# Top-k selection of the sample tokens: four sorted segments on 128 partitions and merges, in place of 32 serial rounds on 32 partitions

**Profiler page.** How to read it: one execution, slowest core, us unless ns; L and a number is a source line. 1 busy time by engine, 2 the same in 40 slices (tenths; PEclk the granted TensorE clock), 3 DMA queues, 4 the chain that set the end, 5 groups by cost and what they waited for, 6 DMA issues and landing times.

```text
span 1618.5 us, 27656 instructions
## 1 busy us (share of the span) xinstructions
PE 1443.4 (89%) x10549; PEld 1285.7 (79%) x10549; DVE 1138.1 (70%) x1592; ACT 843.3 (52%) x1254; POOL 358.3 (22%) x388
## 2 busy tenths in 40 slices
PE   6996666679999977988499999999999999999995
PEld 4756332378999977888499999999999999999994
DVE  4139885236655446864478888889888888888883
ACT  2221221334344335543277777777777777777772
POOL 3022200208899940100100110303003030020000
PEclk9998557889999997999699999999999999999998
DMA  7432500833556663426159999999999999999980
GB/s 254 178 104 83 143 1 26 312 118 117 183 222 226 227 237 106 157 87 240 42 209 364 347 379 363 374 359 359 379 354 371 361 371 368 350 377 361 372 348 15
DMA packets 67630, 398.25 MB, mean 246 GB/s; under 512 B 8227, under 2 KB 29795, under 8 KB 39587
## 3 DMA queue, kind: packets, MB, share of 16 engines
q1 hardware_dynamic: 56626, 364.89, 59.7%
q0 software_dynamic: 9088, 29.37, 6.0%
q10 hardware_dynamic: 1776, 2.14, 0.4%
HBM read 379.42 MB, written 16.95 MB: 245 GB/s over the span
## 4 chain that ended last, share of the span: by engine, by line
PE 80%; DVE 11%; ACT 4%; issue 3%; DMA 1%; POOL 0%; POOLq 0%; SPq 0%; ACTq 0%; DVEq 0%
PE ps L968 11%; PE ps L969 10%; PE ps L970 10%; PE ps L521 5%; PE ps L991 5%; PE ps L993 5%; PE ps L992 5%; PE ps L523 5%; PE ps L522 5%; PE ps L509 4%; DVE arena L1553 2%; DVE arena L1552 2%; PE ps L501 2%; DVE ring_lo L1437 1%; PE ps L792 1%
## 5 line engine op out<-in xcount | busy, mean ns | idle before, releaser
L969 PE MATMUL ps<-ring_lo,split 128*128 128x256 f32 x1056 | 298.9, 283 | 0.0
L968 PE MATMUL ps<-split 128*128 128x256 f32 x944 | 269.9, 286 | 1.5 <-DVE split L1871 1.5
L970 PE MATMUL ps<-split 128*128 128x256 f32 x944 | 268.1, 284 | 0.0
L1437 DVE TENSOR_TENSOR ring_lo<-ring,chunk_hi 128x1024 fp32r<-128x1024 f32 x100 | 135.2, 1353 | 154.7 <-ACT chunk_hi L1045 154.4
L1819 DVE TENSOR_TENSOR ring_lo<-ring,split 128x2048 fp32r<-128x2048 f32 x88 | 201.7, 2292 | 45.0 <-ACT split L1296 44.5
L1045 ACT CAST chunk_hi<-ring 128x1024 fp32r<-128x1024 f32 x100 | 104.8, 1049 | 217.1 <-PE ps L523 169.8
L969 PEld LDWEIGHTS ps<-ring_lo,split 128*128 128x128 f32 x1056 | 200.1, 189 | 4.7
L968 PEld LDWEIGHTS ps<-split 128*128 128x128 f32 x944 | 179.9, 191 | 5.8 <-issue 1.9
L523 PE MATMUL ps<-xn_lo,chunk_hi 128*128 128x288 f32 x608 | 183.4, 302 | 0.0
L970 PEld LDWEIGHTS ps<-split 128*128 128x128 f32 x944 | 180.0, 191 | 0.0
L1296 ACT CAST split<-ring 128x2048 fp32r<-128x2048 f32 x88 | 169.1, 1922 | 0.0
(11 more groups left out here) (310 smaller groups left out, 3446.5 us busy)
## 6 DMA issues: line engine op xcount, KB each, us to landing
ring<-wmoe SPq DMA_DIRECT2D x132, 1536.0 KB, 8.8
arena<-wmoe SPq DMA_DIRECT2D x44, 1536.0 KB, 8.6
ring<-wpre SPq DMA_DIRECT2D x41, 1536.0 KB, 7.3
s_b<-arena POOLq DMA_DIRECT2D x8, 640.0 KB, 3.3
arena<-s_b SPq DMA_DIRECT2D x8, 640.0 KB, 3.9
arena<-ck SPq DMA_DIRECT2D x32, 128.0 KB, 3.0
arena<-cv POOLq DMA_DIRECT2D x32, 128.0 KB, 3.1
ring<-ck SPq DMA_DIRECT2D x32, 128.0 KB, 3.5
```

What stands on the lines that cost most here:

```text
L968: mm(o, xg_hi[:, e % 2, k, :], hi[:, c], start=(k == 0), stop=False)
L969: mm(o, xg_hi[:, e % 2, k, :], lo[:, c], start=False, stop=False)
L970: m = mm(o, xg_lo[:, e % 2, k, :], hi[:, c], start=False, stop=(k == KD - 1))
L1437: V.tensor_tensor(ring_lo[:, n % RING, w], ring[:, n % RING, w], chunk_hi[:, c % 2, :], ALU.subtract).then_inc(S["chunk_lo"], 1)
```

**Old kernel.**

| what | value |
|---|---|
| time, median of 3 runs | 1620.38 us (1619.38 to 1622.37) |
| the profiled execution: its time, its span | 1620.28 us, 1618.5 us |
| busy: TensorE, VectorE, ScalarE, GpSimd | 89%, 70%, 52%, 22% |
| chain that ended last: TensorE, VectorE, ScalarE | 80%, 11%, 4% |
| last score sum over the prompt's heads ends | 123.8 us |
| the first 8 sample rounds | 138.5 to 159.4 us |
| TensorE waits for the normed keys (L650) | 16.9 us, until 164.9 us |
| first prompt logits to last prompt values | 167.6 to 267.0 us |

**Computes.**

```python
def indexer_topk(qi, wi, ki, q_pos, ksel):
    s = jnp.einsum('bthd,bsd->bths', qi, ki)
    score = jnp.einsum('bths,bth->bts', jax.nn.relu(s), wi) * INDEX_SCALE
    score = jnp.where(key_pos[None, None, :] <= q_pos[None, :, None], score, -jnp.inf)
    _, idx = lax.top_k(score, ksel)
    return idx

def sparse_attend(q, kg, vg, idx, q_pos):
    ...
    logits = jnp.einsum('btngd,btsnd->btngs', qg, kg) * ATTN_SCALE
    p = jax.nn.softmax(jnp.where(valid, logits, -jnp.inf), axis=-1)
    out = jnp.einsum('btngs,btsnd->btngd', p, vg)
```

**Modification.** The 1056 keys of a sample are cut into four segments of 264 (`SEG`), one per block of 32 partitions; segments 2 and 3 with their signs turned. 33 rounds on 128 partitions x 264 sort each segment completely: one ahead of the prompt's score sums and two in each of their 16 steps. The prompt's second selection moves behind the norm of the keys. Then the best 256 of each pair of segments are taken (`merge_first`), eight bitonic stages sort them (`sort_stage`, two in each of the prompt groups 0 to 3), and the last merge gives the 256th value `least` and the count above it (group 4). Groups 5 to 7 find the keys that equal it, rank them with a scan, and write `sel`. The 8 rounds ahead of the groups and the 3 in each group go.

```diff
@@ -236,6 +236,9 @@
     rq = v(B_RQ, 48)
     rq_p, rq_s = v(B_RQ, NB // 4, 8, 2), v(B_RQ + 32, 4)
     out_s = v(B_OS, 256)
+    seg_w, seg_l = v(B_PB + 2816, SEG), v(B_PB + 2816 + SEG, SEG)
+    merge = [v(B_QIB + 64, 256), v(B_QIB + 320, 256)]
+    tied, ranks = v(B_QI, NKEY), v(B_QI + NKEY, NKEY)
     prob = [v(B_PB, NKEY), v(B_PB + NKEY, NKEY)]
     probt = [v(B_PB + 2 * NKEY, 9, 128), v(B_PB + 2 * NKEY + 1152, 9, 128)]
     sc = v(B_SC, NKEY)
@@ -1546,13 +1549,70 @@
         V.tensor_copy(sc[0:NS, 0:PAST], flat)
         link(V.tensor_tensor(sc[0:NS, PAST:NKEY], ps[0:NS, 7, 0:NS], const("nmask")[0:NS, :], ALU.add))
         V.memset(st[:, 0:2], 0.0).then_inc(S["sc"], 1)
+        for k in range(4):
+            o = slice(32 * k, 32 * k + 32)
+            if k < 2:
+                m = V.tensor_copy(seg_w[o], sc[0:NS, k * SEG:(k + 1) * SEG])
+            else:
+                m = V.tensor_scalar(seg_w[o], sc[0:NS, k * SEG:(k + 1) * SEG], -1.0, None, ALU.mult)
+        link(m)
 
         def topk(work, mx, rounds, parts=P):
             for _ in range(rounds):
                 link(V.max(mx, work))
                 link(V.match_replace(work, mx, work, GONE))
 
+        def sort_round(n):
+
+            best = seg_l[:, 8 * n:8 * n + 8]
+            link(V.max(best, seg_w))
+            link(V.match_replace(seg_w, best, seg_w, GONE))
+
+        def merge_first():
+
+            lo = merge[0]
+            V.tensor_scalar(lo[0:32], seg_l[64:96, 8:SEG], -1.0, None, ALU.mult)
+            link(V.tensor_copy(lo[32:64], seg_l[96:128, 8:SEG]))
+            V.tensor_tensor(merge[1][0:32], seg_l[0:32, 0:256], lo[0:32], ALU.max)
+            link(V.scalar_tensor_tensor(out=merge[1][32:64], in0=seg_l[32:64, 0:256], scalar=-1.0, in1=lo[32:64],
+                                        op0=ALU.mult, op1=ALU.min))
+
+        def sort_stage(k):
+
+            h = 128 >> k
+            src, to = (merge[(k + 1) % 2][0:64].rearrange("p (a b c) -> p a b c", b=2, c=h),
+                       merge[k % 2][0:64].rearrange("p (a b c) -> p a b c", b=2, c=h))
+            V.tensor_tensor(to[:, :, 0], src[:, :, 0], src[:, :, 1], ALU.max)
+            link(V.tensor_tensor(to[:, :, 1], src[:, :, 0], src[:, :, 1], ALU.min))
+
+        least, above = st[0:NS, 120:121], st[0:NS, 121:122]
+
+        def merge_last():
+
+            top, other = merge[1][0:32], merge[0][0:32]
+            link(V.tensor_scalar(other, merge[1][32:64], -1.0, None, ALU.mult))
+            link(V.tensor_tensor(top, top, other, ALU.max))
+            link(V.tensor_reduce(least, top, AX.X, ALU.min))
+            link(V.tensor_scalar(other, top, least, None, ALU.is_gt))
+            link(V.tensor_reduce(above, other, AX.X, ALU.add))
+
+        def ties():
+
+            link(V.tensor_scalar(tied[0:NS], sc[0:NS, :], least, None, ALU.is_equal))
+
+        def tie_ranks():
+
+            link(V.tensor_tensor_scan(ranks[0:NS], ones[0:NS, 0:1].broadcast_to([NS, NKEY]), tied[0:NS], above, ALU.mult, ALU.add))
+
+        def choose():
+
+            link(V.scalar_tensor_tensor(out=tied[0:NS], in0=ranks[0:NS], scalar=float(TOPK_S), in1=tied[0:NS],
+                                        op0=ALU.is_gt, op1=ALU.mult))
+            V.scalar_tensor_tensor(out=sel[0:NS, :], in0=sc[0:NS, :], scalar=least, in1=tied[0:NS],
+                                   op0=ALU.is_lt, op1=ALU.max).then_inc(S["sel"], 1)
+
         it = 0
+        sort_round(0)
         for qk in range(2):
             nk = 128 * (qk + 1)
             acc = scp[:, qk, 0:nk]
@@ -1568,17 +1628,20 @@
                     if r == 0:
                         link(m)
                 m.then_inc(S["pi_acc"], 1)
+                sort_round(2 * it + 1)
                 dve.wait_ge(S["pi_acc"], it + 1)
+                sort_round(2 * it + 2)
                 it += 1
             link(V.scalar_tensor_tensor(out=acc, in0=nc01[:, qk, 0:nk], scalar=NEG, in1=acc, op0=ALU.mult, op1=ALU.add))
-        for qk in range(2):
+        def prompt_topk(qk):
+
             nk = 128 * (qk + 1)
             acc = scp[:, qk, 0:nk]
             topk(acc, st[:, 112:120], TOPK_P // 8)
             V.scalar_tensor_tensor(out=selp[:, qk, 0:nk], in0=acc, scalar=-2.0e38, in1=nc01[:, qk, 0:nk],
                                    op0=ALU.is_gt, op1=ALU.max).then_inc(S["selp"], 1)
-        topk(sc[0:NS, :], st[0:NS, 112:120], ROUNDS_FIRST)
-
+
+        prompt_topk(0)
         dve.wait_ge(S["kv_ev"], 3)
         ksq = v(B_OS, 256)
         for i in range(3):
@@ -1602,6 +1665,8 @@
                 m = V.tensor_scalar(qb[o, :, p, r], src, param("gq")[o], None, ALU.mult)
         m.then_inc(S["qb"], 1)
         dve.wait_ge(S["rq"], 1)
+        prompt_topk(1)
+        merge_first()
 
         groups = [(n, qk) for n in range(4) for qk in range(2)]
 
@@ -1635,11 +1700,20 @@
         for i in range(10):
             if i < 8:
                 p_max(i)
-                topk(sc[0:NS, :], st[0:NS, 112:120], ROUNDS_EACH)
+                if i < 4:
+                    sort_stage(2 * i)
+                    sort_stage(2 * i + 1)
+                elif i == 4:
+                    merge_last()
+                elif i == 5:
+                    ties()
+                elif i == 6:
+                    tie_ranks()
+                else:
+                    choose()
                 p_norm(i)
             if 2 <= i:
                 p_out(i - 2)
-        V.tensor_scalar(sel[0:NS, :], sc[0:NS, :], -2.0e38, None, ALU.is_gt).then_inc(S["sel"], 1)
 
 
         def s_max(bp):
```

More of the change, by code:

```diff
@@ L51 @@
 PI_IN_Q = (4, 3, 3, 3, 3)
-ROUNDS_FIRST, ROUNDS_EACH = 8, 3
+SEG = NKEY // 4
 KIDX_BY_POOL = 4
```

**Effect.** Run time went down by 0.57%.

The changed kernel takes 1610.34 us (median of 6 runs, 1605.96 to 1615.26), the kernel before 1619.01 us in the same comparison: a ratio of 0.9943, 95% interval [0.992, 0.9965]. That is 8.7 us faster, where 33 us were forecast.

The account below looks back on a forecast made before the run. VectorE was taken to bound the kernel where the change acts. The 21 us saved ahead of the groups pay for the longer sums; groups fall from 99 to 66 us: 1620.4 - 33 = 1587 us, range 1576 to 1602.

Parts of the forecast that it names:

- The loop's price: Score-sum loop: 33 added rounds of about 1.0 us, half fitting VectorE's idle time; sums end near 143 us instead of 124.
- The merges hide: Prompt groups: the new selection's merge stages, 1 to 3 us a group, hide beside the exponentials.
- the pace of the groups: Prompt groups: without the rounds TensorE sets it, 65 us by busy share 36.1/55, taken as 66 instead of 99.
- waits for transposes' copies: Prompt groups: named as pulling against the gain from a higher clock; no size of their own given.
- a higher clock with a fuller TensorE: Prompt groups: a fuller TensorE may get a higher clock and go below 65 us.
- What lies behind: Everything after the prompt groups: moves earlier unchanged, keeping the 33 us gained, 1620.4 to 1587 us.

**Why the prediction was wrong.**

**The loop's price was right.** The forecast was 33 rounds of about 1.0 us among the score sums, the sums' end near 143 us, TensorE's key and value projection from 130 to 150 us, and the first logits at 167 us. The trace of the changed kernel has the masking at the end of the sums at 141.2 us, the projection from 128.4 to 152.5 us, and the first float32 logits at 169.6 us. In the three profiled executions with the new rounds these logits start at 166.7 to 169.7 us, in the three with the 8 old rounds ahead of the groups at 163.5 to 167.9 us. What the change spends and saves ahead of the groups cancels, within about 3 us.

**The merges hide, as forecast.** The new selection's steps in the prompt's eight attention groups were to hide beside the exponentials. With all of them in, TensorE's wait for VectorE's normalization is 0 in the groups, where it was 10.3 us.

**The step that failed is the pace of the groups.** The prediction said that without VectorE's rounds TensorE sets it, and scaled the groups' 99 us by TensorE's busy share of 36.1/55 to 65 us, taken as 66. The groups took 89.9 us. The scaling takes every idle microsecond of TensorE as VectorE's doing. In the kernel before, TensorE's two main waits in the groups were 10.3 us for VectorE's normalization and 21.2 us for ScalarE's copy of the transposes; only the first belonged to the rounds. The second stayed at 20.3 us. The prediction did name the "waits for transposes' copies", but put the groups at 66 us all the same, 1 us above the scaled time.

**The main cause: a ring through ScalarE's order, hidden just behind VectorE's rounds.** ScalarE runs the exponentials of group i before it copies the transposes of group i-1, so logits, maximum, exponentials, copy, values and the next logits are one serial chain, 23.4 us for two groups in the changed kernel. The kernel before took some 24.8 us for two groups (99.1 / 4); in its chain the rounds and the links of this ring take turns. So the rounds' removal could give little. Three runs show it. Without the groups' rounds and with nothing in their place, the kernel before took 1604.5 us, 14.5 us less for some 62 us of VectorE work removed, and the wait for the copy was 21.2 us as before. With the copy put ahead of the exponentials, the changed kernel took 1598.6 us instead of 1610.3, the wait fell to 7.1 us and the groups to 77.9 us. The same exchange in the kernel before gave a ratio of 0.9998 [0.9983, 1.0014]: there the rounds still held the groups, at 96.1 us.

The copy is held up although its data are ready: its transposes end at 203.5 us, and it starts at 206.2 us, with the end of the exponentials of the next group. The Trainium skill, "TensorE: Matmul & The Clock Gate", in the section on the array's architectural detail, says that ScalarE and VectorE take their queues strictly first in, first out; by that rule only a change of the program's order lets the copy go first. The traces agree: the exchange alone let the copy start at 197.26 us, with the end of its transposes at 197.24 us.

**The clock did not come to help.** The prediction allowed for a higher clock with a fuller TensorE. The granted clock over the groups was 0.57 of full speed before and 0.54 after. That matters, since the ring holds the logits and values: with TensorE's waits filled with extra matmuls the clock over the groups was 0.64, two groups took 19.6 and 20.8 us where it rose instead of 23.4, and the kernel took 1597.0 us. Of the 24 us by which the groups missed the forecast 66, the exchange on ScalarE accounts for 12. The other 12 stayed: with it the groups needed 77.9 us at a clock of 0.57, with TensorE busy 68.2 of 78.7 us and waits of 7.1 us for the copy and 3.0 us for VectorE. The forecast would have needed a higher clock or shorter waits besides; no run here reached it.

**What lies behind roughly kept the gain.** The rest of the kernel was forecast to move earlier unchanged. In the two profiled executions the changed kernel was 7.5 us ahead at the end of the groups and 5.2 us at the end (spans of 1613.3 against 1618.5 us), and its execution is the longest of six; by the medians it is 8.7 us ahead.

**What to carry to other kernels.**

Before a busy engine's work is taken away, look at the bottleneck's idle time by releaser: the part that ends at that engine is a first estimate of what can be won (10.3 us here, where the groups got 9.3 us shorter), and the rest is another path, perhaps as long as the one removed. The Trainium skill says in "Perfetto Trace Analysis", under the optimization strategies, that where the matmul engine idles waiting for others, the engines that block the critical path are to be optimized. Here the engine with the most work beside it, VectorE, was not the one that ended most of its idle time, as 21.2 us of waits on ScalarE against 10.3 us on VectorE show. In a software pipeline over in-order engines, follow one lap of the loop through every engine's program order: an instruction that is ready but stands behind one of the next iteration ties two iterations into one chain. Exchanging the two gave 11.7 us here, about as much as the faster selection, but nothing clear of the noise as long as the slow selection was in.

**What the runs showed of the hardware.**

With the copy ahead of the exponentials, the clock of the changed kernel was at half speed (0.50, 1.2 GHz) already from 156 to 168 us, where TensorE was busy 3.4 of 12 us, and stayed there for five more stretches, to 228 us, in which TensorE was busy 10.2 to 11.3 of 12 us each. Only the stretch from 228 us, with less of it busy, shows 0.93:

```profile
156.00:168.00 12.00, 3.41 (x12) 2.10 (x12) 11.09 (x36) 2.08 (x3) 5.45 (x11) 0.50 0.86 261
168.00:180.00 12.00, 11.33 (x28) 4.81 (x27) 4.88 (x14) 4.65 (x17) 5.52 (x11) 0.50 0.70 218
...
216.00:228.00 12.00, 10.22 (x29) 5.51 (x29) 7.33 (x9) 5.15 (x17) 0.00 (x0) 0.50 0.01 2
228.00:240.00 12.00, 8.10 (x29) 3.26 (x27) 7.92 (x11) 3.46 (x12) 0.00 (x0) 0.93 0.00 0
```

What made it rise there these runs do not settle. The prompt groups ran at anything from 0.54 to 0.64 in the six profiled executions, one of each kernel. The logits of the second query block took 17.4 us at 0.54 (the changed kernel) and 13.3 us at 0.62 (the kernel before without the groups' rounds).

The rounds themselves: a `max` took 1.25 us on 32 x 1056 float32 values and 0.43 us on 128 x 264, so the same number of values spread over four times the partitions took about a third of the time.
